# One operation moved in each engine's order of a hand-written loop: `turn_k`, `silu_k`, and `conv_k` with `coefficients`

**Trace summary.** One profiled execution on the slowest core, in us unless ns is written; L12 is line 12 of the kernel. 1 busy time (PEld: TensorE's weight loads), 2 busy tenths in 40 slices (PEclk: granted clock), 3 DMA queues, 4 the chain that ended last, 5 costly groups with the idle time before them and its releaser, 6 DMA issues.

```text
span 2942.5 us, 58157 instructions
## 1 busy us (share of the span) xinstructions
PE 2698.8 (92%) x24892; PEld 2265.1 (77%) x24892; DVE 1216.7 (41%) x2427; ACT 1236.1 (42%) x2210; POOL 1289.3 (44%) x780
## 2 busy tenths in 40 slices
PE   4699999999999556999999999999999999998898
PEld 0277777777778346888888888888888888887897
DVE  1222222222400424555555555555555555554323
ACT  2423333333322334445545653564455356433332
POOL 2133333333355425554455455545544554551354
PEclk8899999999999688999999999999999999997999
DMA  7834444444431211221222222122212222214454
GB/s 278 322 132 177 180 178 179 178 185 186 180 135 58 85 74 51 80 87 59 95 87 73 66 99 79 55 95 92 74 59 95 83 73 71 94 51 144 172 182 134
DMA packets 98897, 351.54 MB, mean 119 GB/s; under 512 B 10833, under 2 KB 15313, under 8 KB 96210
## 3 DMA queue, kind: packets, MB, share of 16 engines
q1 hardware_dynamic: 98642, 347.82, 33.3%
HBM read 335.59 MB, written 12.19 MB: 118 GB/s over the span
## 4 chain that ended last, share of the span: by engine, by line
PE 77%; ACT 8%; issue 5%; DVE 4%; DMA 3%; POOL 3%; SPq 0%; ACTq 0%; POOLq 0%; DVEq 0%
PE bank L522 7%; PE bank L524 7%; PE bank L523 7%; PE bank L684 6%; PE bank L685 6%; PE bank L686 6%; PE bank L498 3%; PE bank L784 3%; PE bank L826 2%; PE bank L720 2%; PE bank L718 2%; PE bank L719 2%; PE bank L876 2%; PE bank L829 2%; PE bank L842 2%
## 5 line engine op out<-in xcount | busy, mean ns | idle before, releaser
L385 POOL TENSOR_TENSOR wl<-raw,wh 128x1024 fp32r<-128x1024 f32 x210 | 500.7, 2385 | 757.4 <-ACT wh L380 757.4
L380 ACT ACTIVATE wh<-raw 128x1024 fp32r<-128x1024 f32 x226 | 238.7, 1059 | 601.0 <-PE bank L686 320.6
L684 PE MATMUL bank<-hh,wh 128*128 128x512 f32 (+1 forms) x1040 | 416.1, 400 | 49.8 <-POOL wl L385 24.9
L686 PE MATMUL bank<-hh,wl 128*128 128x512 f32 (+1 forms) x1040 | 393.2, 378 | 1.2 <-issue 1.2
L685 PE MATMUL bank<-hl,wh 128*128 128x512 f32 (+1 forms) x1040 | 392.8, 378 | 1.2 <-issue 1.2
L684 PEld LDWEIGHTS bank<-hh,wh 128*128 128x128 f32 x1040 | 205.9, 198 | 89.9 <-POOL wl L385 26.2
L522 PE MATMUL bank<-hh,wh 128*128 128x512 f32 x640 | 256.6, 401 | 11.8 <-POOL wl L328 11.8
L524 PE MATMUL bank<-hh,wl 128*128 128x512 f32 x640 | 250.2, 391 | 0.0
L523 PE MATMUL bank<-hl,wh 128*128 128x512 f32 x640 | 249.9, 391 | 0.0
L328 POOL TENSOR_TENSOR wl<-raw,wh 128x1024 fp32r<-128x1024 f32 x56 | 136.8, 2448 | 251.9 <-ACT wh L323 251.9
L686 PEld LDWEIGHTS bank<-hh,wl 128*128 128x128 f32 x1040 | 205.1, 197 | 37.5 <-issue 1.7
(11 more groups left out here) (277 smaller groups left out, 6049.6 us busy)
## 6 DMA issues: line engine op xcount, KB each, us to landing
raw<-w_in SPq DMA_DIRECT2D x258, 512.0 KB, 3.5
raw<-w_ada SPq DMA_DIRECT2D x124, 512.0 KB, 6.3
raw<-w_out SPq DMA_DIRECT2D x84, 512.0 KB, 3.8
scratch<-w_ada SPq DMA_DIRECT2D x68, 512.0 KB, 6.2
scratch<-keep_g SPq DMA_DIRECT2D x16, 1024.0 KB, 5.6
scratch<-w_in SPq DMA_DIRECT2D x24, 512.0 KB, 6.7
scratch<-xT SPq DMA_DIRECT2D x2, 4096.0 KB, 12.7
keep_y<-scratch SPq DMA_DIRECT2D x30, 256.0 KB, 2.3
```

What stands on the lines that cost most here:

```text
L380: eng.activation(buffers(s)[0], raw[:, s % RAW, :], ACT.Copy).then_inc(sem("rear_hi"), 1)
L385: eng.tensor_tensor(buffers(s)[1], raw[:, s % RAW, :], buffers(s)[0].bitcast(F32), ALU.subtract)\
L684: pe.matmul(ps, w[:, k * P:(k + 1) * P], hhv[:, kk, t0:t1], start=first and k == k0, stop=False)
L686: done = pe.matmul(ps, r[:, k * P:(k + 1) * P], hhv[:, kk, t0:t1], start=False, stop=last and k == k1 - 1)
```

**Starting point.**

- time, median of 3 runs: 2946.66 us (2944.29 to 2948.15)
- the profiled execution's own time: 2944.29 us
- its span, first to last instruction: 2942.5 us
- TensorE, VectorE, ScalarE, GpSimd busy: 92%, 41%, 42%, 44% of the span
- mean granted clock of TensorE: 0.95 of full speed

**Computes.**

```python
def dn_prepare(h, w_in, conv_w, a_log, dt_bias):
    qkv, z, ba = jnp.split(h @ w_in, (DN_QKV_W, DN_QKV_W + DN_V_W), axis=-1)
    qkv = jax.nn.silu(centred_conv(qkv, conv_w))      # 5 taps over the tokens
    q, k, v = jnp.split(qkv, (DN_K_W, 2 * DN_K_W), axis=-1)
    k = l2_norm(k.reshape(bn, l, DN_K_HEADS, HEAD_DIM))
    ...
def gated_delta_rule(q, k, v, g, beta, state):
    lmat = jnp.where(strict, jnp.einsum('nbhid,nbhjd->nbhij', kb, k) * decay, 0.0)
    tmat = lmat + jnp.eye(DN_CHUNK, dtype=F32)
    sol = lax.linalg.triangular_solve(tmat, rhs, left_side=True, lower=True, unit_diagonal=True)
    ...
```

**Change tried.** In each turn but the last, three things change place. TensorE does `turn_k(n)` ahead of `v_quarter(n, 0, 1)` and no longer behind it. ScalarE does `silu_k(n)` ahead of `evict(i, 5)` and no longer behind it. VectorE does `conv_k(n)` ahead of `level_z(i, 5)`, and `coefficients(n)` ahead of `level_z(i, 6)`. No instruction is added or removed, and every semaphore wait is the same.

```diff
@@ TensorE's loop
                 level_w(i, 5)
                 level_d(i, 5)
                 if more:
+                    turn_k(n)
                     v_quarter(n, 0, 1, PB)
-                    turn_k(n)
                 else:
                     z_eighth(i, 6, PA)
                 level_w(i, 6)
@@ ScalarE's loop
                     rear_split_hi(act, base + 5)
                     silu_q(n)
+                    silu_k(n)
                 evict(i, 5)
                 if more:
-                    silu_k(n)
                     keys(n)
                     rear_split_hi(act, base + 6)
                 evict(i, 6)
@@ VectorE's loop
                 turn_inverse(i)
+                if more:
+                    conv_k(n, PA)
                 level_z(i, 5)
                 if more:
-                    conv_k(n, PA)
+                    coefficients(n)
                 level_z(i, 6)
                 if more:
-                    coefficients(n)
                     read_kk(n)
```

**Forecast.** TensorE, busy 92% of the span, was taken as the bound. Turns 1 to 14 add 75.1 us (waits, clock falls, issue stalls), turn 0 6.3: +81 us, 3026, rounded down to 3025; 2985 to 3050 for about 8 in 10.

**Effect.** The edit cost 2.4% of the run time.

| | before | after |
|---|---|---|
| median of the runs, us | 2947.38 (4 runs, 2944.29 to 2948.15) | 3014.98 (4 runs, 3014.66 to 3021.11) |
| profiled run, us | 2944.29 | 3013.7 |
| its span, us | 2942.5 | 3011.9 |
| mean granted clock of the span | 0.95 | 0.94 |
| turns 1 to 14, us | 1417.79 | 1487.43 |

The ratio is 1.0236, with a 95% interval of 1.0219 to 1.0254. The change costs 67.6 us in the medians and 69.4 us in the two profiled runs. The forecast was 3025 us, with a range of 2985 to 3050 for about 8 cases in 10; it was 10 us too high.

The account below looks back on a forecast made before the run.

Parts of the forecast that it names:

- part one: `conv_k` ahead of `level_z(5)`: TensorE waits 3.11 us more in the middle of `level_w(5)` in most turns, 1.43 in turn 0.
- a turn without a fall: Head-loop turn in which TensorE's clock does not drop to half: 98.37 + 3.11 = 101.48 us, plus any issue stalls.
- what would show it: List of signs expected in the profile after, among them TensorE's L802 <- L1838 waits up from 8.9 to some 60 us.
- Parts two and three: `turn_k` ahead of `v_quarter` 1: no cost; `coefficients` ahead of `level_z(6)`: taken as 0, bounds -0.4 to +1.8 us a turn.
- The covers that the prediction named: `silu_k` done long before `turn_k` needs it; L1707 at 0.17 us, ahead of L385, so `coefficients` ends near `level_z(6)`'s release.
- The fall of the clock: TensorE's clock dropping to 0.50 at the new wait in `level_w(5)`: in all 15 turns, 4.9 us each.
- Its upper end, 7 us: Everything from the resumed `level_w(5)` to `level_w(6)`, 8.56 us with 0.48 of waits, runs at half clock: 7 us a turn.
- Turn 15 and the tail: Last turn of the head loop and what follows it: turn 15 is not touched, nothing added to the sum.
- The first: Rival: the wait in `level_w(5)` comes, but TensorE's clock falls only as before; 41.8 us of new waits, 2988 us; chance 0.18.
- The second: Rival: `coefficients` holds `level_z(6)` and makes a second wait, 1.8 us a turn, 27 us more, 3052 us; chance 0.08.
- The third: Rival: `conv_k` fits into VectorE's idle time because the casts of `turn_inverse` end earlier; 2947 us; chance 0.03.
- The fourth: Rival: faster, TensorE keeps 2.4 GHz in the level steps, giving back about 35 us of clock falls; 2912 us; chance 0.03.

Follow-up runs that it names:

- the filled kernel: The kernel after the change, with twelve unused 128x512 matmuls between the second and third group of `level_w(5)` in turns 0 to 14: 2964.15 us, ratio 1.0046.
- the filled kernels: The kernels after and before the change, each with twelve unused 128x512 matmuls a turn in the middle of `level_w(5)`: 2964.15 us after, 2950.28 us before.
- the woven kernel: The kernel before, with pieces of `v_quarter` 1 to 3 moved on TensorE between groups of the level steps and into `refine_h`: 2860.44 us, ratio 0.9701.

**Why the prediction came out as it did.**

**The wait (part one): the mechanism right, its size somewhat too high.** The forecast was 15 x 3.88 less the old gaps, 41.8 us, and L802 <- L1838 went from 8.9 to 50.9, which is 42.0. That the two agree so closely is in part luck, for the list of before has a wait in `level_w(5)` in six turns only: in the other nine the same time went in three gaps of 0.12 us, too short for the list. The sum used 3.11 us a turn, 101.48 for a turn without a fall. Seven such turns of the filled kernel take 101.04 in the mean, so the wait adds 2.7. The step that was missed stands in turn 1 of the kernel before, which the 98.37 came from:

```profile
1257.92 1.08 PE L802 MATMUL bank<-scratch 128*128 128x128 f32 x8 [0.42 <-ACT scratch L1369]
1259.42 0.63 PE L802 MATMUL bank<-scratch 128*128 128x128 f32 x4 [0.43 <-DVE scratch L1838]
```

There TensorE has a wait of 0.43 us ahead of its fourth group, on the second `level_z(5)`. With `conv_k` ahead of both, VectorE does the two `level_z(5)` in one piece, and the wait ahead of the third group takes the place of the one ahead of the fourth. The third group starts 3.0 us later against the casts (4.66 us behind them, 1.63 before), the fourth only 2.6 (5.25 in turn 1 of the filled kernel, 2.66 before). The remark under what would show it, "up to some 60", was wrong against the prediction's own sum, which gives 51. That the new wait swallows what TensorE loses ahead of it is in the trace: turn 4 has an issue stall of 1.20 us in `k_quarter` 3, its wait is 2.51 us in place of 3.16, and it takes 106.00 us, about what the turns without a stall take (105.8 to 106.2).

**Parts two and three: nothing, as forecast, but for this combination only.** Moved with `conv_k` they cost nothing that can be told (3014.98 against 3014.63 us without them). The covers that the prediction named are in the trace: VectorE is idle 1.80 us between `coefficients` and `level_z(6)`, L1707 takes 0.17 us in place of 1.94, and no wait of TensorE on `silu_k` is in the list. L1707 is now done before GpSimd's next L385 starts:

```profile
1600.16 2.37 POOL L385 TENSOR_TENSOR wl<-raw,wh 128x1024 fp32r<-128x1024 f32 x1 [15.51 <-ACT wh L380]
```

In each of turns 0 to 14 of the kernel before, L1707 started some 0.5 us behind the start of an L385 and ended 0.02 to 0.03 us behind its end. The Trainium skill, GPSIMD Engine Reference, section Key points, has VectorE's instructions in a two-port mode, or with two inputs in SBUF, contend with GpSimd for the SBUF interfaces; by that rule the little instruction is short where no GpSimd instruction runs beside it, and the trace agrees. The 1.77 us of VectorE's time that are saved in a turn give no time back: they stand ahead of idle time. What each part costs without its cover, the prediction gave only in part, and low: alone the three moves cost 87, 71 and 33 us.

**The fall of the clock: it came, at nearly the forecast price.** It was forecast in all 15 turns and came in all 15. The price of one was put at 4.9 us, a choice between two ends and not a working. From the third group of `level_w(5)` to `level_w(6)` turns 1 to 14 take 12.7 to 14.2 us, in sum 188.5; without a fall it is 8.63 to 8.64 in most of the filled kernel's turns. (188.5 - 14 x 8.64) / 14 = 4.8. The prediction's reason for going above 3.8, that the return waits for a `v_quarter` 1 that now comes later, fits the lengths: falls of 13.7 us, where the six long ones of before had about 10. Its upper end, 7 us, should have been 7.6 by its own row (8.56 less 0.48 of waits, doubled, less 8.56).

So the term of the sum that was mis-sized is the turn without a fall, and not the fall. Turns 1 to 14 were to grow by 75.1 us and grew by 69.6: the turns without a fall were put 14 x 0.44 = 6 us too high and the falls 1 us, while issue stalls and the second fall of turn 6 brought 2 us that were not in the sum. What lies ahead of turn 1 was to grow by 6.3 and grew by 6.8, which is partly chance too: 1.4 of these 6.8 us lie ahead of turn 0's casts, where nothing was changed.

That the clock and the wait are two costs, and not one seen twice, is what the filled kernels show: with TensorE kept busy through most of the wait, the fourteen turns are 58.2 us shorter, though the third group starts no earlier. The prediction leaned on the Trainium skill here (TensorE: Matmul & The Clock Gate, section What's actually happening: throttled by default, released by activity). Added work that costs nearly nothing, 39 us for 6.5 in the kernel before, fits that rule, and the trace agrees, with 0.99 as the mean clock of those fourteen turns where the turns of the earlier trace rows stand at 1.00 and 0.95.

**Turn 15 and the tail: forecast unchanged, measured 7.1 us shorter.** No instruction of it was moved. Its records show less time at 0.50: 38.6 us against 56.5 before. The kernel with `conv_k` alone has 297.09 us there, with 54.5 at 0.50, and its wait in the loop is the same. In the traces of the other kernels this stretch takes 295.2 to 300.4 us wherever it can be counted the same way, so the one before stands near the upper end and the one after below all others. The 7 us are a matter of how long the clock was low there, and no run ties that to the change. It is the larger piece of the miss. On the scale of the profiled runs the sum stood at 3026 and the run at 3013.7, some 12 us lower: 7.1 are here and 4.9, net, ahead of it; in the medians it is 10, because the forecast had been rounded down.

**The rivals.** The first, no more falls than before and 2988 us, is out: four more turns fell, and each fell longer. The second, `coefficients` as a second wait, did not come in the full change and did in the kernel with that part alone, at 87 us and not 27: the wait there is 2.69 us and not 1.8, and falls of the clock came with it. The third, casts that end earlier, is out too: the four take 3.93 us, as before. The fourth, time won back from the clock in the level steps, was right as a mechanism and wrong for this change: the woven kernel has it. The time that was written beside it, 2912, counted the falls alone, and the waits among the sparse groups, worth as much again, come along with them.

**What to carry to other kernels.**

In a stream that is in order, an earlier result on a second engine is worth only what waits for it, and costs what it is put in front of: read the idle time ahead of that place and subtract it from the length of what is moved in. That is an upper bound, as a wait further on may go for it: here it gave 3.1 us and 2.7 came. On TensorE a wait of 2 to 3 us had a second price in this kernel, slow matmuls behind it, 4.8 us on 2.7 us of added wait. The same independent work, cut into pieces and put where the waits are, earned both back here.

**What was not expected of the hardware.**

- Matmuls could be added for nothing. 180 of 128x512 in the kernel before changed its time by 0.07% (interval -0.02% to +0.16%).
- A late and slow TensorE hides what follows. Waits and falls are not to be added over the places of one turn: three moves with 33, 71 and 87 us cost 66 together. How much of that is the first wait and how much the half clock behind it, the runs do not separate.
- One wait of 1.6 to 2.4 us went along with a fall in 13 turns of 13 though the matmuls around it are dense, and two of 1.1 us or less in one turn brought none, in two turns. With sparse groups around them, the waits of 0.1 to 0.6 us of the kernel before go along with a fall in 11 turns of 14; with dense work in their place no fall is left.
- A small VectorE instruction (L1707, 128x4) that started beside a GpSimd L385 lasted until that had ended, 1.94 us, in all 15 turns; it takes 0.17 us with no GpSimd instruction beside it.
- TensorE's stalls on its own issue ahead of L784 grew with twelve matmuls more in a turn: from 3.6 us (3 times) to 5.9 us (5 times) in the kernel before, and from 4.1 us (3 times) to 7.1 us (6 times) in the one after. Why is open.
